# Load and input projection of a hybrid NSA / S5 / ConvFFN step as one program per engine, with split F32R products

**Profile.** The page is one execution under the profiler, slowest core; times in us unless marked ns, Lnnn a source line. Parts: engine busy times, 40 slices in busy tenths (PEclk is TensorE's granted clock), DMA queues, the critical chain, the costliest instruction groups (busy, mean ns, idle before and its releaser), DMA issues. The chain is left out here.

```text
span 1856.7 us, 28945 instructions
## 1 busy us (share of the span) xinstructions
PE 1666.4 (90%) x11565; PEld 1415.2 (76%) x11566; DVE 1141.2 (61%) x1664; ACT 637.2 (34%) x1050; POOL 837.2 (45%) x630
## 2 busy tenths in 40 slices
PE   5999999969989999877989889999999995899997
PEld 4655788956555555456979889999999994788997
DVE  3356206776453544219231589989999884678876
ACT  4001115644443444311133443333333335433322
POOL 0000100042214121211125588888888884689984
PEclk8999999979999999887989999999999997899998
DMA  6212516411326234355033112222222222344212
GB/s 241 71 63 77 223 26 232 178 57 57 102 70 204 64 96 182 110 170 156 4 80 105 60 53 69 77 84 78 71 69 69 76 79 77 102 137 136 97 46 92
DMA packets 124540, 187.64 MB, mean 101 GB/s; under 512 B 17498, under 2 KB 96898, under 8 KB 122048
## 3 DMA queue, kind: packets, MB, share of 16 engines
q1 hardware_dynamic: 110336, 124.84, 20.8%
q0 software_dynamic: 13200, 60.30, 9.6%
q10 hardware_dynamic: 872, 0.66, 0.1%
HBM read 149.46 MB, written 40.68 MB: 102 GB/s over the span
## 5 line engine op out<-in xcount | busy, mean ns | idle before, releaser
L2798 POOL TENSOR_TENSOR w_rest<-w_raw,w_up 128x1024 fp32r<-128x1024 f32 x88 | 213.6, 2458 | 5.9 <-ACT w_up L2629 4.2
L2590 PE MATMUL ps<-g_up,wd_up 128*128 128x258 f32 x616 | 134.1, 301 | 43.7 <-DVE acc L3043 15.3
L2499 PE MATMUL ps<-s_up,w_up 128*128 128x258 f32 x704 | 145.3, 288 | 25.0 <-DVE hu L2942 17.4
L2985 DVE SCALAR_TENSOR_TENSOR cv<-hu,ccol,cv 128x1024 f32<-128x1024 f32 x88 | 156.5, 1779 | 0.8
L2791 POOL TENSOR_TENSOR w_raw<-w_raw 128x512 f32<-128x512 f32 x88 | 150.2, 1706 | 13.6 <-DMA w_raw<-in_w_up 8.4
L2870 POOL TENSOR_TENSOR wd_rest<-wd_raw,wd_up 128x256 fp32r<-128x256 f32 (+2 forms) x120 | 139.4, 1195 | 33.9 <-ACT wd_up L2704 32.3
L1623 POOL DMA_INDIRECT unit<-in_cache_kv_sel,rows x64 | 61.0, 953 | 188.4 <-PE ps L1404 99.3
L2499 PE MATMUL ps<-s_rest,w_up 128*128 128x258 f32 x704 | 142.6, 284 | 0.0
L2499 PE MATMUL ps<-s_up,w_rest 128*128 128x258 f32 x704 | 142.5, 284 | 0.0
L2590 PEld LDWEIGHTS ps<-g_up,wd_up 128*128 128x128 f32 x616 | 101.0, 201 | 50.4 <-issue 26.2
L1719 DVE TENSOR_REDUCE top<-ps 128x1 f32<-128x384 f32 (+4 forms) x124 | 71.2, 585 | 108.9 <-PE ps L1302 63.4
(11 more groups left out here) (517 smaller groups left out, 4127.1 us busy)
## 6 DMA issues: line engine op xcount, KB each, us to landing
w_raw<-in_w_up SPq DMA_DIRECT2D x44, 512.0 KB, 4.4
g_kept<-cv SPq DMA_DIRECT2D x22, 516.0 KB, 3.1
g_raw<-g_kept SPq DMA_DIRECT2D x22, 516.0 KB, 5.4
wd_raw<-in_w_down SPq DMA_DIRECT2D x88, 128.0 KB, 2.6
unit<-in_cache_kv_win POOLq DMA_DIRECT2D x16, 512.0 KB, 4.4
x_kept<-xT SPq DMA_DIRECT2D x1, 4128.0 KB, 25.4
xT<-x_kept SPq DMA_DIRECT2D x1, 4128.0 KB
x_kept_again<-added_row SPq DMA_DIRECT2D x8, 516.0 KB, 3.2
```

Of the source, the lines that this page charges most:

```text
L2499: mm = pe.matmul(k.ps[:, bank + c, 0:HQ], ws[f % 2][:, w, a, :], xs[block][:, a, c * HQ:(c + 1) * HQ], start=(block in OPENS and a == 0 an ...
L2590: mm = pe.matmul(k.ps[:, bank + h, 0:HQ], ws[n % 2][:, w, m, :], xs[slot][:, block, h * HQ:(h + 1) * HQ], start=(r <= R_S1 and m == 0 and ...
L2798: pool.tensor_tensor(group(k.w_rest[f % 2], g), group(k.w_raw[f % 2], g), group(k.w_up[f % 2], g).bitcast(F32), ALU.subtract).then_inc(w_s ...
L2985: dve.scalar_tensor_tensor(k.cv[:, z, 0:SEQ], hu[:, z, 1 - n:SEQ + 1 - n], w, k.cv[:, z, 0:SEQ], ALU.mult, ALU.add)
```

**Timings so far.**

- median of 3 runs: 1854.34 us (1853.66 to 1856.87)
- profiled execution, span: 1856.7 us
- TensorE busy: 1666.4 us (90%)
- VectorE busy: 1141.2 us (61%)
- ScalarE busy: 637.2 us (34%)
- GpSimd busy: 837.2 us (45%)
- first transpose of x: 9.15 us
- first product of the projection: 36.55 us
- first transpose of u (in compress): 275.45 us

**Task.**

```python
h = rmsnorm(x, p['norm_mix'])                  # x * rsqrt(mean(x*x) + EPS) * g
z = h @ w_in                                   # 1024 x 1816
q, kv_c, kv_s, kv_w, gl, u = jnp.split(z, cuts, axis=-1)
...                                            # compressed, selected and window attention; u: SSM scan, GLU
x = x + concat([o_nsa, ssm_glu(y_ssm, p)]) @ p['w_out']
x = x + (silu(a) * g) @ p['w_down']            # a, g = split(causal_conv3(rmsnorm(x) @ w_up))
return rmsnorm(x, norm_final)                  # and the new K/V rows and states
```

**Change tried.** The two stages become one block. The gain of the norm is applied as `hT = xT * gain` and split into a high part rounded to fp32r (ScalarE, `hT_up`) and the rest (VectorE, `hT_rest`). The weights come in 11 chunks and are split likewise (ScalarE `high`, GpSimd `low`). Each product is the sum of three F32R products, high*high, low*high, high*low. The norm factor is multiplied in when PSUM is read. The order is u (4 jobs), K/V and gates (27 jobs: 3 column chunks by 9 token tiles), q (4 jobs). u is computed with channels on partitions and stored to DRAM by 8 + 1 transfers per job, through one staging tile; the transposes of u in compress, and of the samples' u in the SSM stage, are gone. The table work of the SSM stays. Cut to its core:

```diff
-            for n in range(2):
-                sp.dma_start(k.xtok[:, 4 * n:4 * n + 4], xv[:, 4 * n:4 * n + 4]).then_inc(x_loaded[n], 16)
+            for n in range(4):
+                sp.dma_start(k.xtok[:, 2 * n:2 * n + 2], xv[:, 2 * n:2 * n + 2]).then_inc(x_loaded[n], 16)
...
+            load_w(0)
+            load_w(1)
...
+            sp.dma_start(k.x_kept, k.xT[:].rearrange("p a t -> p (a t)")).then_inc(k.x_spilled, 16)
+            sp.wait_ge(projected, 1)
+            load_w(2)
...
+            def store_u(b):
+                sp.wait_ge(taken, b + 1)
+                to = k.u_kept.rearrange("(s c) (g n) -> g c s n", c=GC, g=G)
+                for g in range(8):
+                    sp.dma_start(to[8 * b + g], k.u_stage[GC * g:GC * g + GC]).then_inc(k.u_spilled, 16)
+                sp.dma_start(k.us_kept[P * b:P * b + P], k.u_few[:, b]).then_inc(k.u_spilled, 16)
...
         @block.tensor
         def _(pe):
-            scaling.multiply(pe)
-            for j, (kind, t) in enumerate(JOBS):
-                bank = 4 * (j % 2)
-                if j >= 2:
-                    pe.wait_ge(left_act, j - 1)
-                    pe.wait_ge(left_dve, j - 1)
+            for j, (kind, b, t) in enumerate(JOBS):
+                bank = first_bank(j)
+                w = j if kind == "u" else NU + b if kind == "kv" else NU + 3 + b
+                if kind == "u" and b >= 2:
+                    pe.wait_ge(taken, b - 1)
+                elif kind == "kv" and j - NU < 6:
+                    pe.wait_ge(taken, 3 if j - NU < 3 else 4)
+                elif kind == "kv":
+                    pe.wait_ge(kv_left, j - NU - 5)
...
+                if t == 0:
+                    pe.wait_ge(w_upper, w + 1)
+                    pe.wait_ge(w_split, w + 1)
                 for a in range(KD):
-                    on = dict(start=(a == 0), stop=(a == KD - 1))
...
+                    for m, (ws, hs) in enumerate(((chunks.up[w], k.hT_up), (chunks.rest[w], k.hT_up), (chunks.up[w], k.hT_rest))):
+                        on = dict(start=(a == 0 and m == 0), stop=(a == KD - 1 and m == 2))
+                        if j == 0 and m == 2:
+                            pe.wait_ge(h_split, a + 1)
+                        if kind == "kv":
+                            n = P if t < NT else NB
+                            mm = pe.matmul(k.ps[0:n, bank, 0:NW], hs[:, a, t * P:t * P + n], ws[:, a, :], **on)
+                        else:
+                            for c in range(3):
+                                mm = pe.matmul(k.ps[:, bank + c, 0:TG], ws[:, a, :], hs[:, a, c * TG:c * TG + TG], **on)
+                    if j == 1 and a == 5:
+                        spread_factor()
...
         @block.gpsimd
+            def low(n):
+                pool.wait_ge(w_upper, n + 1)
+                pool.tensor_tensor(chunks.rest[n][:], chunks.raw[n][:], chunks.up[n][:].bitcast(F32), ALU.subtract).then_inc(w_split, 1)
...
         @block.scalar
-            scaling.keep(act)
...
+            high(0)
...
+            for a in range(KD):
+                act.activation(k.hT_up[:, a], k.xT[:, a], ACT.Copy, scale=k.vcol[:, a:a + 1]).then_inc(h_upper, 1)
+            high(1)
...
+            for j in range(NU, NU + NKVJ):
+                _, c, t = JOBS[j]
+                n = P if t < NT else NB
+                act.wait_ge(projected, j + 1)
+                if j == NU:
+                    act.wait_ge(*k.u_stored)
+                act.activation(k.kv[0:n, t, c * NW:(c + 1) * NW], k.ps[0:n, first_bank(j), 0:NW], ACT.Copy,
+                               scale=k.stat[0:n, 3, t:t + 1]).then_inc(kv_left, 1)
...
         @block.vector
+            def take_u(b):
...
+                if b == 0:
+                    dve.wait_ge(factor_kept, 3)
+                else:
+                    dve.wait_ge(k.u_spilled, 16 * 9 * b)
...
             for a in range(KD):
-                scaling.scale(dve, a)
+                dve.wait_ge(h_upper, a + 1)
+                dve.scalar_tensor_tensor(k.hT_rest[:, a], k.xT[:, a], k.vcol[:, a:a + 1], k.hT_up[:, a].bitcast(F32),
+                                         ALU.mult, ALU.subtract).then_inc(h_split, 1)
...
@@ stage_compress @@
-            for x in range(8):
-                if x >= 4:
-                    pe.wait_ge((u_act, u_dve)[x % 2], x // 2 - 1)
-                for a in range(4):
-                    mm = pe.transpose(k.ps[:, 4 + x % 4, a * P:a * P + P],
-                                      k.U[:].rearrange("p g s c -> p (g s c)")[:, (4 * x + a) * P:(4 * x + a + 1) * P], k.ident[:])
-                mm.then_inc(u_turned, 1)
```

More of the change, by code:

```diff
@@ L100, in plan, with __init__, stage_project @@
     k.off_tmp = o
-def stage_load(nc, k):
+class Chunks:
+    def __init__(self, k, at):
+        small, wide = (k.off_u, k.off_u + 8192), (k.off_u, k.off_u + 17024)
+        self.raw, self.up, self.rest = [], [], []
+        for n, (kind, c) in enumerate(W_CHUNKS):
+            width = KVG // 3 if kind == "kv" else P
+            place = wide[(c + 1) % 2] if kind == "kv" else small[c % 2]
+            self.raw.append(at(f"w_raw_{kind}{c}", [P, KD, width], F32, place)[0])
+            rest, o = at(f"w_rest_{kind}{c}", [P, KD, width], F32R, place)
+            self.rest.append(rest)
+            self.up.append(at(f"w_up_{kind}{c}", [P, KD, width], F32R, o)[0])
+W_CHUNKS = [("u", b) for b in range(4)] + [("kv", c) for c in range(3)] + [("q", b) for b in range(4)]
+def stage_project(nc, k):
     at = k.at
-    k.xtok, o = at("xtok", [P, NT, D_MODEL], F32, k.off_q)
+    k.xtok, _ = at("xtok", [P, NT, D_MODEL], F32, k.off_q)
     k.xs, o = at("xs", [NB, D_MODEL], F32, k.off_kv)
@@ L110, in stage_load @@
     k.square, o = at("square", [P, 2, D_MODEL], F32, o)
[L111 to L119, removed]
+    k.hT_rest, _ = at("hT_rest", [P, KD, TOK], F32R, k.off_mix)
@@ new lines, in stage_project @@
+    k.hT_up, o = at("hT_up", [P, KD, TOK], F32R, k.off_tmp)
+    k.factor_mix, o = at("factor_mix", [P, TOK], F32, o)
+    k.u_stage, o = at("u_stage", [P, CH, NCH], F32, o)
+    assert o <= k.off_tmp + KD * KVG * 4 + KD * NSAW * 4, o
+    k.u_few, _ = at("u_few", [P, 4, NB], F32, k.off_u + 16896)
+    chunks = Chunks(k, at)
+    wv = k.dram["w_in"][0].rearrange("(k p) n -> p k n", p=P)
+    NW = KVG // 3
+    NU, NKVJ = 4, 3 * (NT + 1)
+    JOBS = [("u", b, 0) for b in range(4)] + [("kv", c, t) for c in range(3) for t in range(NT + 1)] + [("q", b, 0) for b in range(4)]
@@ new lines, in stage_project @@
+    KV_BANKS = (0, 1, 2, 4, 5, 6)
+    BT_FILLS, KK_FILLS = 8, 4
+    BT_JOBS = {NU + 8 + x: x for x in range(BT_FILLS)}
+    KK_JOBS = {NU + 22 + x: x for x in range(KK_FILLS)}
+    TABLE_JOB = 2
+    plan_early(nc, k)
+    k.x_kept = nc.dram_tensor("x_kept", (P, KD * TOK), F32, kind="Internal").ap()
+    S = nc.alloc_semaphore
+    x_loaded = [S(f"x_loaded{n}") for n in range(4)]
+    xs_loaded, vec_loaded, crow_loaded = S("xs_loaded"), S("vec_loaded"), S("crow_loaded")
+    const_made, xt_ready, xt_act, xt_dve, vt_ready, vt_kept = (
+        S("const_made"), S("xt_ready"), S("xt_act"), S("xt_dve"), S("vt_ready"), S("vt_kept"))
@@ new lines, in stage_project @@
+    stat_set, squares_summed, inverted, rooted, spread, factor_kept = (
+        S("stat_set"), S("squares_summed"), S("inverted_mix"), S("rooted_mix"), S("spread_mix"), S("factor_kept"))
+    h_upper, h_split = S("h_upper"), S("h_split")
+    w_small_in, w_wide_in = [S(f"w_small_in{n}") for n in range(2)], [S(f"w_wide_in{n}") for n in range(2)]
+    w_upper, w_split, projected = S("w_in_upper"), S("w_in_split"), S("projected")
+    taken, kv_left, rows_out, cmp_out = S("taken"), S("kv_left"), S("rows_out"), S("cmp_out")
@@ new lines, in stage_project @@
+    k.x_spilled = S("x_spilled")
+    ldt_in, b_in, c_in, d_in, pages_in, lane_made = S("p_in"), S("b_in"), S("c_in"), S("ssm_d_in"), S("pages_in"), S("lane_made")
+    sined, to_sine, params, formed, bw_made, e_made, cw_made = (
+        S("sined"), S("to_sine"), S("params"), S("formed"), S("bw_made"), S("e_made"), S("cw_made"))
+    bt_turned, bt_copied = S("bt_turned"), S("bt_copied")
+    bt_out = [S(f"bt_out{n}") for n in range(2)]
+    kk_ready, kk_copied, kk_added = S("kk_ready"), S("kk_copied"), S("kk_added")
@@ new lines, in stage_project @@
+    k.kk_out = [S(f"kk_out{n}") for n in range(2)]
+    k.prompt_in, k.e_out, k.cw_out, k.pb_out, k.bt_out = S("prompt_in"), S("e_out"), S("cw_out"), S("pb_out"), bt_out
+    k.wc_loaded, k.rows_known = S("wc_loaded"), S("rows_known")
+    p_link = S("p_link")
+    PAR, C_T = 1, 2
+    k.cmp_rows_stored = (cmp_out, 16 * NT)
+    k.stores.append(k.cmp_rows_stored)
+    n_rows_out = [0]
+    k.project_sems = [*x_loaded, xs_loaded, vec_loaded, crow_loaded, const_made, xt_ready, xt_act, xt_dve, vt_ready, vt_kept, stat_set,
+                      squares_summed, inverted, rooted, spread, factor_kept, h_upper, h_split, *w_small_in, *w_wide_in, w_upper,
```

(264 more changed lines are left out.)

450 lines of the change are left out of this document (73 added, 377 removed).

**Estimate beforehand.** TensorE was taken to bound the projection, savings moving the end one for one. 56 (products) + 16.5 (start) - 4 (factor) - 12 (gaps) is about 56 us, rounded down to 54: 1800 us, between 1788 and 1818.

**Effect.** The edit saved 2.8% of the run time.

The changed kernel takes 1804.47 us (median of 4 runs, 1800.95 to 1811.65) against 1855.61 us for the kernel before (4 runs): 51.1 us less, a ratio of 0.9722 with a 95% interval of 0.9695 to 0.9749. The profiled execution after has a span of 1809.9 us, 46.8 us under that of before. One execution of the kernel before, taken beside the later experiments, was slow (1953.72 us at a granted clock of 0.811) and enters no ratio.

A forecast was written before the change was run, and what follows sets the result against it.

The forecast's parts named there:

- TensorE has no idle gap in the projection: From first product at 36.55 us to the transposes of u, TensorE sets the time; savings move the end one for one.
- Products, 227 us to 171 us: Projection products for q, K/V and u: split products at 158 and about 123 ns per matmul save 56 us.
- The start at 20 us: Products no longer wait for the norm factor; the first starts at 20 us instead of 36.55, saving 16.5 us.
- Spreading the factor: Spreading the norm factor moves into the stream of products and costs 4 us there.
- 10 to 14 us given back: Gaps in the projection: PSUM reads of u wait for the former block's store, the third job for factor and chunk.
- The splits on ScalarE and GpSimd fit beside the products.: Splitting work on ScalarE and GpSimd during the projection fits beside the products; no cost was put on it.
- The removed transposes of u: Removing these 4 us before compress brings about nothing, since they hid the first gathers of compress.
- The way to a slower kernel: u-block chain of 20 us or more delays chunks and tables, TensorE's clock drops: over 60 us lost, near 1862; slower 0.03.

The follow-up runs named there:

- the repeated run: The changed kernel itself run again with nothing altered, as the measure for the experiments: 1804.84 us, ratio 0.9709 to the kernel before.

**Why the time came out near the prediction, and which of its steps failed.**

The main cause of the 51 us: the projection's products became cheap as split F32R products. With one float32 product in place of the three, and all else as changed, the kernel took 1839.5 us, 34.7 us more. The second cause is the earlier start: with the norm factor put back ahead of the first product it took 1822.17 us, 17.3 us more. With both undone it took 1855.84 us, against 1858.51 us for the kernel before on the same chip (ratio 0.9988, 0.9971 to 1.0006): no difference that can be told.

Point by point:

- That TensorE has no idle gap in the projection and every later stage starts after it, so that a saving moves the end one for one. Right: the gain was 54.5 us when compress began and 51.5 us when the FFN began.
- Products, 227 us to 171 us, from the pace of split products in later stages. Right, with 170 us measured, 158 ns for 344 columns and 122.5 ns for 264. What it did not say is how the 57 us part: 43 us are the split's and 14 us the layout's, since with float32 products in the new layout they take 213 us. The Trainium skill, FP8 and Floating Point Precision, TensorE Precision Notes, says that true float32 takes four passes through the array. The trace agrees: a float32 product of 344 columns took 581 ns, 145 for each of four passes, and the three split products took 3 x 158 = 474 ns. The ratio is 0.82 and not 0.75, as one split product takes a little more than a quarter of the float32 one.
- The start at 20 us, 16.5 us saved. Right: 21.09 us, 15.5 us saved.
- Spreading the factor costs 4 us inside the stream of products. Mis-sized: 2.26 us, since the 4.1 us of the kernel before were taken at a mean clock of 0.69 in 28 to 37 us.
- 10 to 14 us given back on the chain of factor, read of PSUM and store of each u block. This step named the wrong gap. A store landed in 2.0 us (median), and TensorE waited 0.3 us for a read of u in all. What was given back inside the stage was 6.6 us of waits, 4.9 of them for the SSM's output tables, and about 7 us of full speed lost, half of the time in which TensorE worked at half clock (21.1 to 24.4, 62.0 to 68.8 and 153.6 to 157.6 us): 14 us. That this is near the 12 us of the forecast is luck, as other waits and the clock made it up.
- "The splits on ScalarE and GpSimd fit beside the products." This step failed. They fit beside TensorE's products, but for 3.1 us ahead of the first of them, and not beside VectorE's table work. Six VectorE operations of that work that met a GpSimd split were lengthened by 2.3, 4.4, 4.4, 4.4, 2.1 and 2.1 us, 20 us together, each read as its duration less that of the same operation undisturbed. Three more were lengthened by 0.8, 1.2 and 2.1 us: one of the table work and two that write the rests of h. TensorE asked for the tables at 148.7 us and had them at 153.6; less 20 us, they would be ready near 134 us by this estimate. The Trainium skill, GPSIMD Engine Reference, Specifications, says that GpSimd shares its interfaces to SBUF with VectorE and contends with instructions that have two SBUF inputs; the trace agrees, an operation of 0.17 us took 4.59. That the splits lengthen these operations is read from their overlap in the trace, and it came again in the repeated run (an operation of 0.28 us took 2.48, one of 2.29 us took 6.72). That they are why the tables came late, and what the end would gain without them, was not tried.
- The removed transposes of u bring about nothing, as they hid the first gathers. Put at nothing, it cost about 4 us, and by way of the clock. The stretch from the last product to compress's first tile transpose shrank from 4.3 to 3.0 us, but TensorE is idle for all of it now and falls to 1.2 GHz for 21 us, and compress took 103.4 us against 98.0. With 22 transposes that nothing reads in that gap the clock stayed at 2.4 GHz, compress was 6.5 us shorter and a wait of 2.2 us for a gather showed, yet the kernel took 1803.44 us against 1804.84: no gain at the end. The Trainium skill, TensorE: Matmul & The Clock Gate, HAM oscillation, says that waits between bursts of matmuls throw the array back to its lower clock; at this place the trace agrees, half clock behind a gap of 3.0 us and none behind one of 0.8 or 0.6 us. A gap is not the only way there: at 62.0 us the clock fell for 6.8 us amid 39 matmuls of 16 columns with a gap of 0.8 us ahead of them, and in the repeated run it fell there too, with no wait ahead of them.
- The way to a slower kernel: chain, chunks, tables and clock together losing over 60 us. Of these the tables and the clock did cost something, but under a third of that.

In sum: 57 + 15.5 saved, less 2.3, less 14 in the stage, and 5 in compress, is 51 us; 51.1 was measured and 56, rounded to 54, was forecast. So close an agreement is in part chance: by the starts of the stages in the profiled executions the gain behind compress is 47 to 52 us.

**What to carry to other kernels.**

Price a new kind of product by the spacing of starts of that kind elsewhere in the same kernel; it held within 1 us of 170 here. When work is moved to GpSimd as free, look for the VectorE operations with two SBUF inputs that will run beside it, above all in long serial chains of small ones: here each meeting cost the rest of the GpSimd operation, however small the VectorE one was. And a wait that is shortened without being removed may bring next to nothing, where TensorE's clock falls in it either way: moving the tables' products by one job cut the wait from 5.3 to 3.5 us, and the kernel took 1805.12 us against 1804.84.

**What the runs showed of the hardware.**

- A VectorE operation on 16 partitions and 128 elements took 4.70 us beside a GpSimd `tensor_tensor` of 4.77 us, against 0.28 us alone; one of 128 by 2048 took 6.72 us against 2.29. Both ended with the GpSimd operation or one duration of their own behind it (60.50 us against 60.35, and 92.30 against 90.15 with 2.29 alone): they look like operations that waited for its end, not like slower ones.
- Loading float32 weights with a stride of eight tokens, as the kernel before did for u, took 336 ns per record against 190 contiguous, and a matmul of 256 columns then took about 500 ns (8.02 us for 16), where one of 344 columns with contiguous weights takes 581 ns. No run changed the stride alone.
- A gap of 3.0 us between two stages was followed by 21 us at 1.2 GHz, seven times its own length; behind gaps of 0.8 and 0.6 us at the same place, with transposes run ahead of compress, the clock stayed at 2.4 GHz.
